# Feed-forward up projection of a float32 transformer: high weights against high and low activations in one 512-column matmul

## The diff under test

The high and low activations `h_hi` and `h_lo` become the two halves of one tensor `h_split`. For the up tile one matmul streams both halves, as 512 columns, against the high weights into a whole PSUM bank; a second, of 256 columns, adds low weights with high activations to the first half. The gate keeps its three matmuls, in bank 2 (bank 3 for the second chunk of a layer), and has a semaphore of its own; TensorE waits for the SiLU of the chunk before ahead of the next gate. ScalarE copies the second half of the up bank to SBUF, and VectorE adds the first half to it before it multiplies with the SiLU. The first up tile of a layer keeps its three matmuls of 256 columns, the third into the other half of the bank. The transposes of `p` at the end of a layer of the first stack move from bank 2 to bank 3, with two waits.

```diff
--- before.py
+++ after.py
@@ -220,7 +220,7 @@
         phase("add", dict(x_ready=4, tiles_done=3), **more)
 
     def ffn(ada, **more):
-        counts = dict(silu_ready=NF, mid=NF, mid_high=NF, mid_ready=NF, up_done=NF, down_done=NF,
+        counts = dict(gate_done=NF, up_copied=NF, silu_ready=NF, mid=NF, mid_high=NF, mid_ready=NF, up_done=NF, down_done=NF,
                       w_high=3 * NF - 4, **slots(SLOT_FF, [NF - 2, NF - 2, NF]))
         n = ada_blocks(ada)
         counts.update(ada_turned=n, ada_stored=n, **slots(SLOT_ADA, [n] * ADA_SLOTS))
@@ -298,8 +298,8 @@
         mid_lo = sb("mid_lo", [P, 2, S], F32R)
         y_hi = sb("y_hi", [P, 512], F32R)
         y_lo = sb("y_lo", [P, 512], F32R)
-        h_hi = sb("h_hi", [P, KT, S], F32R)
-        h_lo = sb("h_lo", [P, KT, S], F32R)
+        h_split = sb("h_split", [P, 2, KT, S], F32R)
+        h_hi, h_lo = (h_split[:, n, :, :] for n in range(2))
         cum = sb("cum", [P, 8])
         wend = sb("wend", [P, 4])
         w_hi = sb("w_hi", [P, PART_DOWN + 1, D], F32R)
@@ -779,7 +779,7 @@
             pe.wait_ge(gains_loaded, 16 * len(gain_loads))
             turn_rows(3, 0, P).then_inc(gains_turned, 1)
 
-            def first_tiles(g, tiles):
+            def first_tiles(g, tiles, apart={}):
 
                 for k in range(KT):
                     pe.wait_ge(sem["h_high"], g("h_high") - KT + k + 1)
@@ -788,7 +788,7 @@
                         pe.matmul(dst, w_lo[:, part, k_cols(k)], h_hi[:, k, :], start=False, stop=False, skip_group_check=True)
                     pe.wait_ge(sem["h_parts"], g("h_parts") - KT + k + 1)
                     for n, (dst, part, _) in enumerate(tiles):
-                        mm = pe.matmul(dst, w_hi[:, part, k_cols(k)], h_lo[:, k, :], start=False, stop=(k == KT - 1), skip_group_check=True)
+                        mm = pe.matmul(apart.get(n, dst), w_hi[:, part, k_cols(k)], h_lo[:, k, :], start=False, stop=(k == KT - 1), skip_group_check=True)
                         if k == KT - 1:
                             yield n, mm
 
@@ -1275,25 +1275,33 @@
 
                     def up_part(b, n, k, start):
 
-                        return three(B(b, 256 * n, 256 * n + 256), 2 * b + n, k_cols(k), h_hi[:, k, :], h_lo[:, k, :],
-                                     start, k == KT - 1)
+                        if n == 0:
+                            return three(B(2, 0, 256), 2 * b, k_cols(k), h_hi[:, k, :], h_lo[:, k, :],
+                                         start, k == KT - 1)
+                        both = B(b).rearrange("p (u s) -> p u s", u=2)
+                        pe.matmul(both, w_hi[:, 2 * b + 1, k_cols(k)], h_split[:, :, k, :], start=start, stop=False,
+                                  skip_group_check=True)
+                        return pe.matmul(B(b, 0, 256), w_lo[:, 2 * b + 1, k_cols(k)], h_hi[:, k, :], start=False,
+                                         stop=(k == KT - 1), skip_group_check=True)
 
                     def up(f, b):
 
                         for n in range(2):
                             s = SLOT_FF + n
                             pe.wait_ge(slot_used[s], g(f"slot{s}") + f)
+                            if n == 0:
+                                pe.wait_ge(sem["silu_ready"], g("silu_ready") + f)
                             for k in range(KT):
                                 mm = up_part(b, n, k, k == 0)
-                        mm.then_inc(sem["up_done"], 1)
+                            mm.then_inc(sem["up_done" if n else "gate_done"], 1)
 
                     def first_two():
 
                         for s in (SLOT_FF, SLOT_FF + 1, 0):
                             pe.wait_ge(slot_used[s], g(f"slot{s}") + 1)
-                        for n, mm in first_tiles(g, [(B(0, 0, 256), 0, True), (B(0, 256, 512), 1, False), (B(1, 0, 256), 2, True)]):
-                            if n == 1:
-                                mm.then_inc(sem["up_done"], 1)
+                        for n, mm in first_tiles(g, [(B(2, 0, 256), 0, True), (B(0, 0, 256), 1, True), (B(3, 0, 256), 2, True)],
+                                                 {1: B(0, 256, 512)}):
+                            mm.then_inc(sem["up_done" if n == 1 else "gate_done"], 1)
                         pe.wait_ge(slot_used[1], g("slot1") + 1)
                         for k in range(KT):
                             mm = up_part(1, 1, k, k == 0)
@@ -1326,12 +1334,15 @@
                             two_chunks(i, i - 1 if lo <= blocks else None)
                     if ph["stack"] == 1:
                         pe.wait_ge(p_loaded, 16 * (ph["layer"] + 1))
+                        pe.wait_ge(sem["ada_stored"], g("ada_stored") + blocks - 1)
                         for k in range(2):
                             for t in range(TT):
-                                mm = pe.transpose(B(2, 256 * k + P * t, 256 * k + P * t + P), p_rows[:, t, P * k:P * k + P], ident)
+                                mm = pe.transpose(B(3, 256 * k + P * t, 256 * k + P * t + P), p_rows[:, t, P * k:P * k + P], ident)
                         mm.then_inc(sem["ple_t"], 1)
                     up(NF - 1, 1)
                     if blocks == ADA_STEPS:
+                        if ph["stack"] == 1:
+                            pe.wait_ge(sem["ple_tc"], g("ple_tc") + 1)
                         ada_turn(at, blocks - 1)
                     down(NF - 2, 0)
                     down(NF - 1, 1, PART_LAST, last=True)
@@ -1805,13 +1816,15 @@
                         act.wait_ge(rows_copied, 1)
                         act.activation(c_act[:, :], pcol[:, 0, C_ROW:SSD_G], ACT.Silu).then_inc(cact_ready, 1)
 
-                    def step(f, b, more=True, first=False):
+                    def step(f, b, more=True, first=False, gate=None):
                         if more and not first:
                             for n in range(2):
                                 s = SLOT_FF + n
                                 high(s, 2 * (1 - b) + n, 16 * (g(f"slot{s}") + f))
+                        act.wait_ge(sem["gate_done"], g("gate_done") + f + 1)
+                        act.activation(silu_g[:, b, :], gate or B(2, 0, 256), ACT.Silu).then_inc(sem["silu_ready"], 1)
                         act.wait_ge(sem["up_done"], g("up_done") + f + 1)
-                        act.activation(silu_g[:, b, :], B(b, 0, 256), ACT.Silu).then_inc(sem["silu_ready"], 1)
+                        copy(mid[:, b, :], B(b, 256, 512)).then_inc(sem["up_copied"], 1)
                         if not first and more:
                             act.wait_ge(sem["down_done"], g("down_done") + f)
                         high(SLOT_FF + 2, PART_DOWN if more else PART_LAST, 16 * (g(f"slot{SLOT_FF + 2}") + f + 1))
@@ -1829,7 +1842,7 @@
 
                     blocks = ada_blocks(ph["ada"])
                     step(0, 0, first=True)
-                    step(1, 1)
+                    step(1, 1, gate=B(3, 0, 256))
                     for lo, hi in runs([i <= blocks for i in range(NF // 2 - 1)], 1):
                         with act.Fori(lo, hi) as i:
                             for b in range(2):
@@ -1841,7 +1854,7 @@
                         act.wait_ge(sem["ple_t"], g("ple_t") + 1)
                         if ph["layer"] + 1 < DEPTH:
                             load_p(ph["layer"] + 1)
-                        copy(qk[:, :], B(2)).then_inc(sem["ple_tc"], 1)
+                        copy(qk[:, :], B(3)).then_inc(sem["ple_tc"], 1)
                     step(NF - 1, 1, more=False)
                     for n in range(2):
                         if ph["att"] and ph["stack"] == 2:
@@ -2460,8 +2473,11 @@
                         if more and not first:
                             for n, what in enumerate(("gate", "up")):
                                 low(SLOT_FF + n, 2 * (1 - b) + n, count + split_index(what, f + 1))
+                        dve.wait_ge(sem["up_copied"], g("up_copied") + f + 1)
+                        dve.tensor_tensor(mid[:, b, :], mid[:, b, :], B(b, 0, 256), ALU.add)
+                        dve.drain()
                         dve.wait_ge(sem["silu_ready"], g("silu_ready") + f + 1)
-                        dve.tensor_tensor(mid[:, b, :], silu_g[:, b, :], B(b, 256, 512), ALU.mult).then_inc(sem["mid"], 1)
+                        dve.tensor_tensor(mid[:, b, :], silu_g[:, b, :], mid[:, b, :], ALU.mult).then_inc(sem["mid"], 1)
                         low(SLOT_FF + 2, PART_DOWN if more else PART_LAST, count + split_index("down", f))
                         dve.wait_ge(sem["mid_high"], g("mid_high") + f + 1)
                         dve.tensor_tensor(mid_lo[:, b, :], mid[:, b, :], mid_hi[:, b, :], ALU.subtract).then_inc(sem["mid_ready"], 1)
```

## The computation

```python
D_MODEL = 1024
D_FF = -(-8 * D_MODEL // (3 * 256)) * 256
...
def first_block(...):
    ...
        f = rms_norm(h, ffn_norm[i])
        h = h + (jax.nn.silu(f @ w_ffn_gate[i]) * (f @ w_ffn_up[i])) @ w_ffn_down[i]
        h = h + jax.nn.sigmoid(h @ ple_w_gate[i]) * (p[i] @ ple_w_proj[i])
...
def swiglu(h, w_gate, w_up, w_down):
    return (jax.nn.silu(h @ w_gate) * (h @ w_up)) @ w_down

def second_block(...):
    ...
    for i in range(DEPTH_2):
        mod = c_act @ ada_w[i] + ada_b[i]
        ...
        x = x + g2 * swiglu(h, ffn_w_gate[i], ffn_w_up[i], ffn_w_down[i])
```

## The kernel as it stood

| | us |
|---|---|
| time, median of 3 runs | 2219.91 (2218.23 to 2220.43) |
| profiled execution, its own time | 2215.38 |
| span of the profile | 2213.6 |
| TensorE busy | 2106.6 (95%) |
| TensorE weight loads busy | 1999.6 (90%) |
| VectorE busy | 1567.1 (71%) |
| ScalarE busy | 1161.8 (52%) |
| mean granted TensorE clock | 0.988 of full speed |

### Its profile

The page is one execution under the profiler, slowest core; times in us unless marked ns, Lnnn a source line. Parts: engine busy times, 40 slices in busy tenths (PEclk is TensorE's granted clock), DMA queues, the critical chain, the costliest instruction groups (busy, mean ns, idle before and its releaser), DMA issues.

```text
span 2213.6 us, 44682 instructions
## 1 busy us (share of the span) xinstructions
PE 2106.6 (95%) x17278; PEld 1999.6 (90%) x17278; DVE 1567.1 (71%) x2508; ACT 1161.8 (52%) x2163; POOL 0.2 (0%) x4
## 2 busy tenths in 40 slices
PE   7899999998999999998999999999898999998999
PEld 6788899987888999898999887999787999898999
DVE  6586788765867887665888666888677885666554
ACT  4455554544555555565455555545465554655443
POOL 0000000000000000000000000000000000000000
PEclk9999999999999999999999999999999999999999
DMA  5455499844545998542999444899444997542665
GB/s 151 131 154 153 148 312 312 259 116 124 151 144 167 309 319 253 168 124 86 310 312 307 135 122 127 262 308 316 111 115 132 320 313 208 159 124 86 195 194 152
DMA packets 546489, 436.49 MB, mean 197 GB/s; under 512 B 27680, under 2 KB 472264, under 8 KB 546248
## 3 DMA queue, kind: packets, MB, share of 16 engines
q1 hardware_dynamic: 545208, 433.16, 64.5%
q10 hardware_dynamic: 1168, 1.77, 0.3%
HBM read 433.82 MB, written 1.05 MB: 196 GB/s over the span
## 4 chain that ended last, share of the span: by engine, by line
PE 81%; DVE 8%; ACT 5%; DMA 2%; issue 1%; DVEq 1%; SPq 1%; ACTq 0%
PE bank L718 13%; PE bank L720 13%; PE bank L719 13%; PE acc L718 8%; PE acc L719 7%; PE acc L720 7%; PE bank L936 2%; PE bank L1258 2%; ACT w_hi L1389 1%; DVE w_lo L1931 1%; PE bank L788 1%; PE bank L787 1%; PE bank L791 1%; DMA wslot<-in_ffn_w_down_dram 1%; PE bank L728 1%
## 5 line engine op out<-in xcount | busy, mean ns | idle before, releaser
L1389 ACT ACTIVATE w_hi<-wslot 128x1024 fp32r<-128x1024 f32 x606 | 629.6, 1056 | 484.1 <-PE acc L720 163.0
L718 PE MATMUL bank<-h_hi,w_hi 128*128 128x256 f32 x2784 | 784.8, 282 | 14.9 <-DVE w_lo L1922 6.4
L720 PE MATMUL bank<-h_hi,w_lo 128*128 128x256 f32 x2784 | 771.4, 277 | 0.0
L719 PE MATMUL bank<-h_lo,w_hi 128*128 128x256 f32 x2784 | 771.0, 277 | 0.0
L1931 DVE TENSOR_TENSOR w_lo<-wslot,w_hi 128x1024 fp32r<-128x1024 f32 x412 | 495.2, 1222 | 172.1 <-ACT w_hi L1389 170.6
L718 PEld LDWEIGHTS bank<-h_hi,w_hi 128*128 128x128 f32 x2784 | 524.3, 188 | 30.0 <-DVE w_lo L1922 12.3
L719 PEld LDWEIGHTS bank<-h_lo,w_hi 128*128 128x128 f32 x2784 | 524.5, 188 | 2.1 <-issue 1.7
L720 PEld LDWEIGHTS bank<-h_hi,w_lo 128*128 128x128 f32 x2784 | 524.1, 188 | 0.0
L718 PE MATMUL acc<-mid_hi,w_hi 128*128 128x256 f32 x1120 | 315.5, 282 | 8.5 <-DVE mid_lo L2467 5.3
L719 PE MATMUL acc<-mid_lo,w_hi 128*128 128x256 f32 x1120 | 309.8, 277 | 0.0
L720 PE MATMUL acc<-mid_hi,w_lo 128*128 128x256 f32 x1120 | 309.6, 276 | 0.0
(11 more groups left out here) (293 smaller groups left out, 3020.7 us busy)
## 6 DMA issues: line engine op xcount, KB each, us to landing
wslot<-in_ada_w_dram SPq DMA_DIRECT2D x192, 512.0 KB, 6.2
wslot<-in_ffn_w_gate_dram SPq DMA_DIRECT2D x88, 512.0 KB, 4.9
wslot<-in_ffn_w_up_dram SPq DMA_DIRECT2D x88, 512.0 KB, 5.5
wslot<-in_ffn_w_down_dram SPq DMA_DIRECT2D x88, 512.0 KB, 4.5
wslot<-in_w_in_dram SPq DMA_DIRECT2D x72, 512.0 KB, 5.3
wslot<-in_sb_w_in_dram SPq DMA_DIRECT2D x48, 512.0 KB, 4.9
wslot<-in_w_ffn_gate_dram SPq DMA_DIRECT2D x44, 512.0 KB, 5.0
wslot<-in_w_ffn_up_dram SPq DMA_DIRECT2D x44, 512.0 KB, 5.5
```

What stands on the lines that cost most here:

```text
L718: pe.matmul(dst, w_hi[:, w, cols], hi, start=start, stop=False, skip_group_check=True)
L719: pe.matmul(dst, w_hi[:, w, cols], lo, start=False, stop=False, skip_group_check=True)
L720: return pe.matmul(dst, w_lo[:, w, cols], hi, start=False, stop=stop, skip_group_check=True)
L1389: return act.activation(dst, src, ACT.Copy)
```

## On the chip

Change in run time: +0.82%.

The changed kernel takes 2236.48 us (2234.63 to 2237.57), the kernel before 2219.07 us in the same comparison. The medians lie 17.4 us apart; the ratio of the two kernels' times is put on record as 1.0082, 95% interval 1.0070 to 1.0094. The kernel is slower, where a gain of 0.3% had been forecast.

The account below looks back on a forecast made before the run. The prediction took TensorE to bound the feed-forward stretch, where the change acts. It summed 2219.9 - 6.8 (merged matmuls) + 1 (layer ends and jitter) = 2214 us, range 2207 to 2221.

Parts of the forecast that it names:

- Where TensorE sets the pace: Feed-forward stretch: TensorE busy for all 80.00 us, VectorE 68.20 us, ScalarE 42.34 us, DMA engines 0.98 of the time.
- The saving of 6.7 ns for each pair of matmuls that became one: Up side of feed-forward layers: one 512-column matmul takes 0.220 us against 2 x 0.1133; 1008 x 6.7 ns = 6.8 us saved.
- The rival in the prediction: Feed-forward matmuls: weight loads set the whole 113.3 ns, so 13 us saved, 2207 us; no chance of its own given.
- ScalarE's copy, VectorE's addition and the new waits: Feed-forward chunks: copy fits in 2.03 us idle, addition (0.41 us) in 1.22 us, SiLU ends 1.75 us before the gate.
- The 1 us charged for layer ends: Layer ends and jitter: 1 us added to the forecast time, nothing for the moved transposes.
- The strongest way to slower: Feed-forward chunks: wide matmul or added VectorE work brings 0.1 us waiting each, 13 us over 132, 2226 us; slower 0.08.

## Review

### Why the prediction was wrong

**Where TensorE sets the pace: right.** It was read from a stretch in which TensorE is busy for the whole 80 us, and the runs agree: 53.5 us more work on VectorE alone changed nothing, and 18.1 of the 21.2 us between the two profiled executions lie in the distances of matmul starts in the feed-forward stretches.

**The saving of 6.7 ns for each pair of matmuls that became one: this step failed.** The prediction took the 113.3 ns of a 256-column matmul as 106.7 ns of streaming and 6.7 ns paid once for each instruction, and from a row of bf16 matmuls took 220 ns for 512 columns in fp32r, 1008 x 6.7 ns = 6.8 us less. This term of the sum had the wrong size and the wrong sign. A wide matmul in fp32r took 232 ns on average in the changed kernel and never less than 225 in any run, where two narrow ones take 227. So the 6.7 ns are not paid once for each instruction, they come again with the second 256 columns, and the row in bf16 did not hold for fp32r.

Nor does the load that is saved give anything back. With one matmul for each chunk and k tile split into two of 128 columns, the kernel before took 2332.9 us, 114 ns more for each added matmul. The two halves start 59 ns apart, but each brings a weight load, and two such loads are never less than 108 ns apart. That is a limit for each matmul; half of the 226 ns of a wide one, 113 ns, is an estimate of what 256 columns take by themselves. The two limits nearly meet at 256 columns, so a wider matmul gets rid of a load that was hidden already. (That the columns and not the loads hold a narrow matmul at 113.3 ns is argued from these two numbers; no run separates them.) The rival in the prediction, that weight loads set the whole 113.3 ns and that 13 us would be saved, named a limit that is close by, but its saving needs 213 ns for 512 columns.

The Trainium skill, in "TensorE: Matmul & The Clock Gate", section "LDWEIGHTS (loading the stationary operand)", gives the load as its number of columns over 1.2 GHz, 106.7 ns for 128. The trace agrees nearly, with the closest loads in fp32r 108 ns apart. The same page, section "Back-to-back issue gap", gives 512 columns 518 cycles of the full clock, 216 ns, for the gap of a matmul with its weight load left out of account: the bf16 matmuls of the kernel before are mostly 216 ns apart, those in fp32r 226 and more, and there the measurement decides.

**What the wide matmul does to others: not in the prediction, and the larger part.** The same 256-column instruction has a pace of 113 and one of 117 to 120 ns. Right behind a wide matmul it is the slower one, and in the changed kernel it lasted, behind 44 of 48 turns of the modulation rows (four float32 transposes), through the 48 down and gate matmuls that follow; in the kernel before, 45 of 48 turns have four slow ones behind them at most. Of the 18.1 us by which the feed-forward stretches grew, 4.6 are in the wide matmuls themselves, 5.2 in the narrow ones right behind them, and 8.4 in the gate and down matmuls.

**ScalarE's copy, VectorE's addition and the new waits: free, as forecast.** With the wide matmul taken apart and all the rest of the change kept, the kernel took 2218.9 us, 1.0006 times the kernel before, though VectorE had 53.5 us more to do. Without copy and addition but with the wide matmul it took 2235.1 us. The 1 us charged for layer ends is too small to be told from the 0.5 us by which the first of these two runs stands above the kernel before.

**The strongest way to slower: the right instruction, another mechanism, and too small.** It was put as a wide matmul or added VectorE work that brings 0.1 us of waiting for each chunk, 2226 us. It was the matmul, and not as a wait: no idle time is recorded before the wide ones. The stretches grew by 18.1 us, 0.14 us a chunk, and the saving of 6.8 us, which the 2226 us still had in them, never came, so the kernel took 2236.5. That 0.1 and 0.14 us are close is luck, since the 0.1 was meant as waiting.

**The main cause**, then: a 512-column matmul in fp32r takes no less time than the two of 256 columns that it replaces and puts TensorE into a slower pace. The change of this one instruction accounts for the loss, since taking it apart alone gave back all of it (2236.5 to 2218.9 us, where the kernel before took 2218.3 beside it). It isn't the layout of the operand: with the 512 columns in one contiguous block the kernel took 2234.5 us. Nor is it the turns between 512 and 256 columns: with all wide ones in a row it took 2232.8 us. Nor is it their nearness: with half of them left, four narrow ones between two, it took 2229.2 us.

What stays open is why the slower pace exists. The runs show two things behind which it comes (a wide matmul, a float32 transpose) and that it can last for 48 matmuls or for 4, but not its mechanism, nor what decides how long it lasts. The kernel before has slow stretches of up to 50 matmuls without a wide one. And in the run with one contiguous block one layer, with all its wide matmuls, had at most seven slow matmuls behind each of its ten turns. Nor was it tried whether the 226 ns come from the type fp32r or from the weights that are loaded meanwhile.

### What to carry to other kernels

Before matmuls are merged into a wider one, find out what the distance of their starts is made of, from both sides. Halve the width of one: if the cost per matmul stays, weight loads are the limit at that width. But that alone would have promised a saving here. So measure the wide one, too: if it takes as long as the narrow ones together, the columns are a limit of nearly the same size, and the matmul saved is worth nothing. The price of a shape that the kernel doesn't have yet is measured in its own type, not taken from another one: here bf16 said 216 ns and fp32r took 226 to 233. And look at the starts of the matmuls that weren't changed, too: 8.4 of 18.1 us of the loss were there.

### What the runs showed of the hardware

- Each fp32r matmul brings a weight load, and two such loads (128 columns) are never less than 108 ns apart in any trace; a matmul of 128 columns adds as much to the time as one of 256 (114 ns), though two of 128 can start 57 to 61 ns apart.
- 512 columns in fp32r take 225 to 236 ns from start to start at the full clock (1.00), in bf16 (with weights of a single row) mostly 216 ns.
- One and the same 256-column fp32r matmul has two paces, 113 and 117 to 120 ns, at the same granted clock and without idle time. The slower one outlives what comes before it: by 4 matmuls at most behind 45 of 48 turns in the kernel before, by 48 behind 44 of 48 in the changed one, and by up to 50 elsewhere in the kernel before.
